# Attention units in another order: heads of token tiles 0 and 3 alternate, then tiles 1, 2 and the sample

## The chip, the cores and the metric

One core of a Trainium2 chip runs the whole program. The metric is device time in microseconds (us) of one execution. The core has a matrix engine (TensorE, PE in the profile, with its weight loads as PEld), a vector engine (VectorE, DVE), a scalar engine (ScalarE, ACT), GpSimd (POOL), and a queue that issues transfers (SyncE, SP). Each engine works through its own instructions in order; semaphores tie them together.

## The reference

Two layers of a streaming encoder run on 512 prompt tokens and 32 sample tokens (which see a cache of 512 past tokens). The change lies in layer 0's attention. It has 12 heads for every token:

- heads 0 to 3 are differential: two 64-wide score maps, each with bias, mask and softmax; the output is (map 0 minus lambda times map 1) times 128-wide values.

```
s = einsum('bqhcd,bkhcd->cbhqk', q, k) * HEAD_DIM ** -0.5
p = softmax(where(visible, s + bias, -inf));  a = p[0] - lam * p[1]
return einsum('bhqk,bkhe->bqhe', a, v)
```

- heads 4 to 11 have one map and 64-wide values: softmax(s + bias) times v.

Before it stand normalisation and the input projection, behind it an output projection, a mixture of experts, the second layer and a second mixture of experts.

## The kernel before, in words

Tokens are cut into five tiles: 0 to 3 are 128 prompt tokens each, 4 is the sample with 32. A unit of attention is one head of one tile, so there are 60 units. How many keys a unit sees depends on its tile (`width`, line 536): 128, 256, 384 and 512 keys for tiles 0 to 3, and 544 for the sample. The text calls heads 0 to 3 long heads (two maps) and heads 4 to 11 short heads (one map).

The list UNITS (line 517) sets the order in which all engines walk the units; in the kernel before it runs over tiles, and in each tile over heads. The loop is written out by hand for each engine and runs with a lead of three units:

- TensorE: in step i the scores of unit i+3 (line 583, into one of two score banks, after VectorE's add has emptied it), the turning of unit i's weights (line 597), and the value product of unit i-1 (line 615).
- VectorE: in step i the finish of unit i+1 (lines 705 to 712: reciprocal of the sums, and for a long head the difference of the two maps), the output copy of unit i-2 (lines 723 and 725), and the add of bias and the maximum for unit i+3 (lines 690 and 693).
- ScalarE: in step i the copy of unit i's turned weights (line 648), then the exponentials of unit i+3 (line 637).

Scores stand in a ring of eight slots (hT in the profile), the other buffers in two or four.

The bias table of the prompt is loaded at the start of the block in two transfers: the near part, the last 128 columns, is all that tile 0 needs (semaphore near_in); the far part has the other 512 columns (far_in). A third transfer brings the sample's table (bias_s_in). VectorE waits for far_in in front of the first unit that needs it, in add_and_max (line 678).

Of the kernel before, what the change touches and what calls it, by code (L numbers as in the profile page):

```python
# [511 lines left out]
def attention(g, a):  # L512
# [1 line left out]


    nc, I = g.nc, g.I
    UNITS = [(tt, h) for tt in range(5) for h in range(12)]
    N = len(UNITS)
    LEAD = 3
    SLOTS = KT  # L520
    with ExitStack() as c:
# [14 lines left out]
        def width(tt):  # L536
            return (tt + 1) * P if tt < 4 else T

        def maps(h):

            return [(h, 0), (h, 64)] if h < 4 else [(4 + (h - 4) // 2, 64 * ((h - 4) % 2))]

        def vcols(h):
            return (h * P, P) if h < 4 else (512 + (h - 4) * 64, 64)


        first, unit_of = [0], []
        for i, (tt, h) in enumerate(UNITS):
            first.append(first[-1] + len(maps(h)))
            unit_of += [i] * len(maps(h))  # L550

        with nc.Block() as block:
            @block.sync
            def _(sp):
                rows = g.bias_rows.tensor
                sp.dma_start(bias[:, :, 512:TW], bass.AP(rows, 512, [[1, P], [RELS, 12], [1, TW - 512]])
                             ).then_inc(near_in, 16)
                sp.dma_start(lamp[:], I["ab_lambda"].rearrange("a g d -> a (g d)").to_broadcast([P, 256]).rearrange(
                    "p (g d) -> p g d", g=4)).then_inc(lam_in, 16)
                sp.dma_start(bias[:, :, 0:512], bass.AP(rows, 0, [[1, P], [RELS, 12], [1, 512]])  # L560
                             ).then_inc(far_in, 16)
                sp.dma_start(bias_s[:], bass.AP(rows, P - TS, [[1, TS], [RELS, 12], [1, T]])
                             ).then_inc(bias_s_in, 16)
# [9 lines left out]
            def _(pe):  # L573
                def scores(i):
                    tt, h = UNITS[i]
                    t0, n = TILES[tt]
                    for m, (f, r) in enumerate(maps(h)):
                        s = first[i] + m
                        if s >= 2:
                            pe.wait_ge(add_done, s - 1)  # L580
                        keys = [(0, width(tt), a.kT)] if tt < 4 else [(0, PAST, a.ckT), (PAST, TS, a.kT)]
                        for k0, w, src in keys:
                            last = pe.matmul(g.ps[0:n, s % 2, k0:k0 + w], a.qT[r:r + 64, f, t0:t0 + n],
                                             src[r:r + 64, f, k0:k0 + w], start=True, stop=True)
                        last.then_inc(s_done, 1)

                def turn(i):
                    tt, h = UNITS[i]
                    n = TILES[tt][1]
                    pe.wait_ge(p_ready, i + 1)  # L590
                    if i >= 2:
                        pe.wait_ge(pt_out, i - 1)
                        if UNITS[i - 2][0] == 4:
                            pe.wait_ge(pt_out_half, UNITS[i - 2][1] + 1)
                    for b in range(-(-width(tt) // P)):
                        w = min(P, width(tt) - b * P)
                        last = pe.transpose(g.ps[0:w, 2, (i % 2) * 512 + b * n:(i % 2) * 512 + b * n + n],
                                            E[0:n, first[i] % SLOTS, b * P:b * P + w], g.ident[0:n, 0:n])
                    last.then_inc(pt_done, 1)
# [60 lines left out]
            @block.vector  # L660
            def _(dve):
                step = Chain(dve, vec)

                dve.wait_ge(lam_in, 16)
                for m in range(2):
                    step(dve.tensor_tensor(lpr[:, m], lamp[:, 2 * m], lamp[:, 2 * m + 1], ALU.mult))
                    dve.tensor_reduce(lamw[:, m:m + 1], lpr[:, m], AX, ALU.add).then_inc(lam_sum, 1)
                dve.wait_ge(lam_exp, 1)
                step(dve.tensor_tensor(lamw[:, 4:5], lamw[:, 3:4], lamw[:, 2:3], ALU.subtract))
                step(dve.tensor_scalar(lamw[:, 5:6], lamw[:, 4:5], -LAM_INIT, None, ALU.add))  # L670
                dve.wait_ge(masked, 1)

                def add_and_max(i):

                    tt, h = UNITS[i]
                    t0, n = TILES[tt]
                    w = width(tt)
                    if tt == 1:
                        dve.wait_ge(far_in, 16)
                    if tt == 4:  # L680
                        dve.wait_ge(bias_s_in, 16)
                    if i >= 4:
                        dve.wait_ge(exp_done, first[i - 3])
                    for m in range(len(maps(h))):
                        s = first[i] + m
                        dve.wait_ge(s_done, s + 1)
                        if s >= SLOTS:
                            dve.wait_ge(pt_done, unit_of[s - SLOTS] + 1)
                        b = bias[0:n, h, 512 - t0:512 - t0 + w] if tt < 4 else bias_s[:, h, :]
                        dve.tensor_tensor(E[0:n, s % SLOTS, 0:w], g.ps[0:n, s % 2, 0:w], b, ALU.add  # L690
                                          ).then_inc(add_done, 1)
                        dve.wait_ge(add_done, s + 1)
                        dve.tensor_reduce(neg[0:n, i % 4, m:m + 1], E[0:n, s % SLOTS, 0:w], AX, ALU.max,
                                          negate=True).then_inc(max_done, 1)

                def finish(i):
                    tt, h = UNITS[i]
                    n, w = TILES[tt][1], width(tt)
                    nm = len(maps(h))
                    dve.wait_ge(exp_done, first[i + 1])  # L700
                    if i >= 4:
                        dve.wait_ge(o_out, i - 3)
                    r = ri[0:n, i % 4, 0:nm]
                    if h >= 4:
                        dve.reciprocal(r, rs[0:n, i % 4, 0:nm]).then_inc(p_ready, 1)
                        return
                    step(dve.reciprocal(r, rs[0:n, i % 4, 0:nm]))

                    step(dve.tensor_tensor(ri[0:n, i % 4, 1:2], ri[0:n, i % 4, 1:2], lamw[0:n, 5:6], ALU.mult))
                    e0, e1 = E[0:n, first[i] % SLOTS, 0:w], E[0:n, (first[i] + 1) % SLOTS, 0:w]  # L710
                    step(dve.tensor_scalar(e1, e1, ri[0:n, i % 4, 1:2], None, ALU.mult))
                    dve.scalar_tensor_tensor(out=e0, in0=e0, scalar=ri[0:n, i % 4, 0:1], in1=e1,
                                             op0=ALU.mult, op1=ALU.add).then_inc(p_ready, 1)

                def out(i):
                    tt, h = UNITS[i]
                    n = TILES[tt][1]
                    c0, w = vcols(h)
                    dve.wait_ge(o_done, i + 1)
                    dve.wait_ge(p_ready, i + 1)  # L720
                    o = g.ps[0:n, 3, (i % 2) * 512:(i % 2) * 512 + w]
                    if h < 4:
                        dve.tensor_copy(a.otok[0:n, tt, c0:c0 + w], o).then_inc(o_out, 1)
                    else:
                        dve.tensor_scalar(a.otok[0:n, tt, c0:c0 + w], o, ri[0:n, i % 4, 0:1], None, ALU.mult
                                          ).then_inc(o_out, 1)

                for i in range(-LEAD, N + 2):
                    if 0 <= i + 1 < N:
                        finish(i + 1)  # L730
                    if 0 <= i - 2 < N:
                        out(i - 2)
                    if i + LEAD < N:
                        add_and_max(i + LEAD)
                dve.wait_ge(o_out, N)
# [1552 lines left out]
def program(nc, ins, outs):  # L2288
    g = Program(nc, ins, outs)
    with g.ctx:  # L2290
        setup(g)
        with ExitStack() as c:
# [27 lines left out]
            with ExitStack() as c2:  # L2320
                a.otok = g.sb("otok", [P, 5, D], c2)
                attention(g, a)
                a.oT = g.hT
                ab_merge(g, a)
# [43 lines left out]
```

## Time and profile before

| what | us |
|---|---|
| median of 3 runs (lowest 2909.89, highest 2913.87) | 2912.97 |
| the profiled execution | 2908.24 |
| its span, from the first to the last instruction | 2906.0 |
| TensorE busy | 2534.3 (87% of the span) |
| VectorE busy | 914.1 (31%) |
| ScalarE busy | 466.1 (16%) |
| mean granted TensorE clock | 0.895 of full speed |

The attention block lies between about 406 and 597 us from the span's start. All times in the text that look like 424 or 513.82 are us from the span's start. PEclk is the granted TensorE clock as a share of full speed: 1.00 is 2.4 GHz and 0.50 is 1.2 GHz.

### The profile page before, as it was taken

To read this page: it belongs to the slowest core of one execution; us is meant where nothing else is said; L and a number is where in the kernel's file an instruction comes from. 1 tells how busy PE (TensorE), PEld (TensorE's weight loads), DVE (VectorE), ACT (ScalarE), POOL (GpSimd) and SP (SyncE) were. 2 spreads that over 40 slices of the span, in tenths; PEclk is the share of its full clock that TensorE was granted. 3 is DMA by queue.
4 is the path that set the end of the run, shared out by engine and by line. 5 is a ranking of instruction groups with operands and counts; after the bars stand their busy time and mean duration, and the time that the engine had idled before them with its cause. 6 is when DMAs were issued, how large, how long until landed. Compare 5 with 4: busy or idle time off the path is not lost. (4 is left out here: it accounts for less than half of the span.)

```text
span 2906.0 us, 37737 instructions
## 1 busy us (share of the span) xinstructions
PE 2534.3 (87%) x14133; PEld 1817.4 (63%) x14133; DVE 914.1 (31%) x2127; ACT 466.1 (16%) x986; POOL 318.5 (11%) x368
## 2 busy tenths in 40 slices
PE   6979969987889999999953999787879999999972
PEld 3568446576666666666631776567666666666651
DVE  1145236734711111111136131443821111111118
ACT  0022024412011111111101121101101111111110
POOL 0000000000012222222210000000002222222210
PEclk8689965787889999999976999988889999999995
DMA  9841030011269999999955050021249999999956
GB/s 385 341 146 59 30 129 1 1 58 71 95 263 407 398 399 406 406 396 395 375 201 182 30 72 15 1 88 48 118 165 388 404 400 406 399 407 395 382 203 250
DMA packets 191656, 676.74 MB, mean 233 GB/s; under 512 B 50178, under 2 KB 57986, under 8 KB 154204
## 3 DMA queue, kind: packets, MB, share of 16 engines
q1 hardware_dynamic: 156924, 599.87, 53.9%
q0 software_dynamic: 33408, 73.61, 6.5%
q10 hardware_dynamic: 1248, 2.23, 0.2%
q8 instruction: 49, 0.80, 0.1%
q14 instruction: 27, 0.22, 0.0%
HBM read 649.18 MB, written 69.93 MB: 247 GB/s over the span
## 5 line engine op out<-in xcount | busy, mean ns | idle before, releaser
L1345 PE MATMUL ps<-hgTB,w 128*128 128x128 f32 x4608 | 537.4, 278 | 17.4 <-ACT hgTB L1415 7.1
L1345 PEld LDWEIGHTS ps<-hgTB,w 128*128 128x128 f32 x4608 | 523.9, 193 | 33.8 <-ACT hgTB L1415 28.4
L1367 PE MATMUL ps<-w,hgTS 128*64 128x256 f32 x2304 | 264.5, 382 | 0.0
L1357 PE MATMUL ps<-w,hidTB 128*128 128x512 f32 x576 | 259.3, 593 | 0.5 <-DVE hidTB L1485 0.5
L1367 PEld LDWEIGHTS ps<-w,hgTS 128*64 128x64 f32 x2304 | 159.0, 137 | 127.4 <-issue 54.6
L1485 DVE TENSOR_TENSOR hidTB<-ps,silB 128x256 f32<-128x256 f32 x72 | 30.6, 424 | 516.6 <-PE ps L1345 501.9
L1357 PEld LDWEIGHTS ps<-w,hidTB 128*128 128x128 f32 x576 | 103.8, 190 | 104.2 <-issue 104.2
L1383 PE MATMUL ps<-w,hidTS 128*64 128x512 f32 x576 | 139.5, 605 | 0.8 <-DVE hidTS L1505 0.8
L1293 POOL DMA_INDIRECT y_pairs<-yS,toS x72 | 73.0, 1014 | 606.8 <-DVE fromS L1468 594.6
L374 PE MATMUL ps<-hT,ring 128*128 128x272 f32 x512 | 121.7, 396 | 12.6 <-PEq L256 12.6
L1270 POOL DMA_INDIRECT hgB<-h_rows,fromB x74 | 75.9, 1025 | 503.1 <-DVE fromB L1463 250.5
L1570 PE MATMUL ps<-ident,yt 128*128 128x128 f32 (+1 forms) x80 | 17.9, 400 | 126.6 <-DVE yt L1584 126.6
L1491 DVE TENSOR_SCALAR yB<-ps,gateB 128x512 f32<-128x512 f32 x72 | 54.0, 750 | 211.9 <-PE ps L1357 211.9
L1743 PE MATMUL ps<-hT,ring 128*128 128x272 f32 x512 | 120.6, 397 | 0.0
L374 PEld LDWEIGHTS ps<-hT,ring 128*128 128x128 f32 x512 | 98.2, 192 | 33.8 <-issue 13.4
L1743 PEld LDWEIGHTS ps<-hT,ring 128*128 128x128 f32 x512 | 97.9, 192 | 22.1 <-issue 1.9
L1415 ACT ACTIVATE hgTB<-ps 128x512 f32<-128x512 f32 x148 | 80.6, 595 | 178.7 <-PE ps L1326 178.7
L1420 ACT ACTIVATE hgTS<-ps 128x512 f32<-128x512 f32 x72 | 43.1, 598 | 402.2 <-PE ps L1334 402.2
L1326 PE MATMUL ps<-ident,hgB 128*128 128x128 f32 x592 | 82.6, 283 | 24.9 <-DMA hgB<-h_rows,fromB 24.9
L1326 PEld LDWEIGHTS ps<-ident,hgB 128*128 128x128 f32 x592 | 64.9, 143 | 53.2 <-issue 27.7
L1498 DVE SCALAR_TENSOR_TENSOR hidS<-ps,gateS,silS 128x128 f32<-128x128 f32 x72 | 25.2, 350 | 228.5 <-ACT silS L1430 228.5
L1570 PEld LDWEIGHTS ps<-ident,yt 128*128 128x128 f32 (+1 forms) x80 | 14.5, 215 | 131.0 <-DVE yt L1584 131.0
(375 smaller groups left out, 3222.5 us busy)
## 6 DMA issues: line engine op xcount, KB each, us to landing
w<-in_exp_w_dram SPq DMA_DIRECT2D x432, 1024.0 KB, 15.5
slab<-in_w_mod_dram SPq DMA_DIRECT2D x12, 4096.0 KB, 24.6
yt<-y_pairs SPq DMA_DIRECT2D x8, 4096.0 KB, 15.0
ring<-in_ab_w_in_dram SPq DMA_DIRECT2D x6, 2048.0 KB, 9.0
ring<-in_c_w_in_dram SPq DMA_DIRECT2D x4, 2048.0 KB, 11.0
w<-in_ab_w_out_dram SPq DMA_DIRECT2D x1, 4096.0 KB, 13.2
h_rows<-htok SPq DMA_DIRECT2D x8, 512.0 KB, 2.6
w<-in_c_w_out_dram SPq DMA_DIRECT2D x1, 4096.0 KB, 13.7
```

The source lines that it names most:

```text
L374: last = pe.matmul(g.ps[:, i % 2, c0:c0 + m], ring[:, n % 2, k, j * P:(j + 1) * P], g.hT[:, k, t0:t0 + m], start=(k == 0), stop=(k == KT - 1))
L1270: pool.indirect_dma_start(hgB[:], None, rows, bass.IndirectOffsetOnAxis(fromB[:], 0), bounds_check=T - 1, oob_is_err=False).then_inc(gotB, 16)
L1293: pool.indirect_dma_start(half_pairs, bass.IndirectOffsetOnAxis(toS[:], 0), yS[:], None, bounds_check=16 * PAIR_ROWS - 1, oob_is_err=False ...
L1326: last = pe.transpose(flat(TURN[half])[:, j * P:(j + 1) * P], hgB[:, k * P:(k + 1) * P], g.ident[:])
L1345: last = pe.matmul(flat(bank)[:, m * P:(m + 1) * P], w13[0][b][:, a, k, m * P:(m + 1) * P], hgTB[:, k, :], start=(k == 0), stop=(k == KT - 1))
L1357: last = pe.matmul(flat(Y[half]), hidTB[:, k, :], w2[0][b][:, k, half * 512:half * 512 + 512], start=(k == 0), stop=(k == 1))
L1367: last = pe.matmul(flat(UPS)[f * SMALL:(f + 1) * SMALL, 0:2 * P].rearrange("p (a n) -> p a n", a=2), hgTS[:, k % 4, k // 4, :], w13[1][b][ ...
L1383: last = pe.matmul(flat(YS)[f * SMALL:(f + 1) * SMALL, :], hidTS[:, k, :], w2[1][b][:, k, f * 512:(f + 1) * 512], start=(k == 0), stop=(k ...
L1415: act.activation(hgTB[:, half * 4:half * 4 + 4, :], flat(TURN[half]).rearrange("p (k t) -> p k t", k=4), ACT.Copy).then_inc(hgtB, 1)
L1420: act.activation(hgTS[:], flat(TURN[0]).rearrange("p (j c t) -> p j c t", j=4, c=2), ACT.Copy).then_inc(hgtS, 1)
L1491: dve.tensor_scalar(yB[:, 512:1024], flat(Y[1]), gateB[:], None, ALU.mult).then_inc(yB_dve, 1)
L1743: last = pe.matmul(g.ps[:, i % 2, c0:c0 + m], ring[:, n % 2, k, j * P:(j + 1) * P], g.hT[:, k, t0:t0 + m], start=(k == 0), stop=(k == KT - 1))
```

## The change

The order of the units is another, and the wait for the far bias stands in front of every unit of a tile other than 0, not of tile 1 alone (tile 3 now comes first).

```diff
-    UNITS = [(tt, h) for tt in range(5) for h in range(12)]
+    UNITS = [(tt, h) for h in range(12) for tt in (0, 3)] + [(tt, h) for h in range(12) for tt in (1, 2, 4)]
...
                     w = width(tt)
-                    if tt == 1:
+                    if tt > 0:
                         dve.wait_ge(far_in, 16)
```

The first 24 units are head 0 of tiles 0 and 3, head 1 of tiles 0 and 3, and so on to head 11: eight long units, then sixteen short ones. The other 36 are head 0 of tiles 1, 2 and the sample, and so on: twelve long, then twenty-four short.

## Rows read from the trace of the kernel before

**Rows 1.** The page: the TensorE clock in 40 equal slices, tenths.

```profile
PEclk8689965787889999999976999988889999999995
```

**Rows 2.** Busy time by stretch: start:end, length, engines, granted clock, DMA share, GB/s.

```profile
492.00:502.00 10.00, 10.00 (x33) 6.76 (x31) 4.16 (x12) 3.53 (x9) 0.00 (x0) 0.50 0.00 1
...
507.00:512.00 5.00, 5.00 (x25) 3.11 (x23) 4.86 (x10) 3.43 (x8) 0.00 (x0) 0.95 0.00 0
512.00:522.00 10.00, 8.17 (x40) 4.70 (x39) 9.54 (x23) 5.37 (x13) 0.00 (x0) 1.00 0.00 0
532.00:542.00 10.00, 10.00 (x64) 6.79 (x63) 6.52 (x17) 5.67 (x13) 0.00 (x0) 1.00 0.00 0
...
550.00:553.00 3.00, 2.73 (x17) 1.77 (x15) 2.86 (x8) 2.00 (x6) 0.00 (x0) 0.81 0.02 5
...
570.00:590.00 20.00, 20.00 (x99) 10.84 (x97) 8.82 (x20) 5.78 (x20) 0.00 (x0) 0.50 0.01 2
```

**Rows 3.** Timeline of TensorE, tile 2's short heads and tile 3's first scores.

```profile
493.61 1.65 PE L583 MATMUL ps<-kT,qT 64*128 64x384 f32 x2
495.19 0.90 PE L597 MATMUL ps<-ident,hT 128*128 128x128 f32 x3
495.88 1.38 PE L615 MATMUL ps<-v,PT 128*128 128x64 f32 x6
497.19 1.65 PE L583 MATMUL ps<-kT,qT 64*128 64x384 f32 x2
...
504.35 2.08 PE L583 MATMUL ps<-kT,qT 64*128 64x512 f32 x4
506.36 0.90 PE L597 MATMUL ps<-ident,hT 128*128 128x128 f32 x3
```

**Rows 4.** By stretch: one short-head step of tiles 0, 1, 2, 3, sample.

```profile
427.54:428.99 1.45, 1.45 (x7) 1.11 (x6) 0.92 (x6) 0.77 (x4) 0.00 (x0) 0.50 0.00 0
457.08:459.60 2.52, 2.52 (x10) 1.75 (x9) 1.20 (x4) 0.99 (x4) 0.00 (x0) 0.50 0.00 0
497.19:500.77 3.58, 3.58 (x13) 2.39 (x12) 1.46 (x4) 1.18 (x5) 0.00 (x0) 0.50 0.00 0
534.63:537.11 2.48, 2.48 (x15) 1.66 (x15) 1.63 (x5) 1.41 (x3) 0.00 (x0) 1.00 0.00 0
577.72:581.62 3.90, 3.90 (x20) 2.04 (x19) 1.76 (x4) 1.18 (x5) 0.00 (x0) 0.50 0.00 2
```

**Rows 5.** By stretch: one long-head step of VectorE, tiles 0, 1, 2, 3, sample.

```profile
417.52:419.53 2.01, 1.67 (x5) 1.18 (x5) 1.83 (x9) 0.99 (x4) 0.00 (x0) 0.50 1.04 381
438.17:441.11 2.94, 2.73 (x9) 1.60 (x9) 2.77 (x10) 1.46 (x5) 0.00 (x0) 0.50 0.00 0
470.48:474.15 3.67, 3.67 (x12) 2.24 (x11) 3.50 (x10) 1.80 (x5) 0.00 (x0) 0.50 0.00 0
513.82:518.22 4.40, 3.45 (x14) 1.73 (x14) 4.22 (x10) 2.23 (x5) 0.00 (x0) 1.00 0.00 0
548.43:552.96 4.53, 3.63 (x20) 1.97 (x18) 4.36 (x11) 2.03 (x6) 0.00 (x0) 0.88 0.01 4
```

**Rows 6.** DMA issues from 385 to 640 us: the far bias, KB, us to landing.

```profile
bias<-bias_rows SPq DMA_DIRECT2D x1, 3072.0 KB, 16.5
```

**Rows 7.** Timeline of SP: the issue of the far bias.

```profile
407.31 0.42 SPq L560 DMA_DIRECT2D bias<-bias_rows  x1
```

**Rows 8.** Timeline of VectorE: first adds of units 0 and 1, a copy, last copy.

```profile
414.32 0.29 DVE L690 TENSOR_TENSOR hT<-ps,bias 128x128 f32<-128x128 f32 x1
...
415.49 0.29 DVE L690 TENSOR_TENSOR hT<-ps,bias 128x128 f32<-128x128 f32 x1
...
423.04 0.28 DVE L723 COPY otok<-ps 128x128 f32<-128x128 f32 x1
423.24 0.28 DVE L690 TENSOR_TENSOR hT<-ps,bias 128x128 f32<-128x128 f32 x1
...
596.74 0.27 DVE L725 TENSOR_SCALAR otok<-ps,ri 32x64 f32<-32x64 f32 x1 [1.07 <-PE ps L615]
```

## The prediction

> **What bounds the kernel now.** Read the page's clock row first: over the whole run the granted TensorE clock goes up and down stage by stage, and slices six and seven, which hold the attention block, are among the lowest [rows 1]. The change touches nothing outside that block, so the next view is the busy time and the clock by stretch inside it [rows 2]. From 492 to 502 (tile 2's short heads) and from 570 to 590 (the sample's) TensorE is busy for the whole stretch at a granted clock of 0.50, that is 1.2 GHz, while VectorE is busy for 4.2 of 10 and 8.8 of 20 us: TensorE at the lower level is the bound. Only from 507, when tile 3's long heads (two maps each) reach it, does it get 2.4 GHz (0.95, then 1.00); it keeps it through tile 3's short heads, and loses it between 550 and 553, in the sample's long heads. There, and in tile 3's long heads, VectorE is the bound (9.54 of 10 us) and TensorE has gaps (8.17 of 10).
>
> Next, one step of the loop on TensorE, as the timeline shows it [rows 3]: the scores of unit i+3, the turning of unit i, the value product of unit i-1, then the next scores. A tile-2 short head takes 497.19 - 493.61 = 3.58 us. The same cut for each kind of short head gives the step times [rows 4], and the same for VectorE's long-head steps (add and maximum twice, the differential finish, the copy of an output) [rows 5].
>
> The last piece is the start. The block's first add is at 414.32 [rows 8]. The far part of the bias, 3 MB, is issued at 407.31 [rows 7] and lands 16.5 us later [rows 6], at 423.8. Now nobody waits for it, since tile 0 needs only the near part and tile 1 comes ten microseconds later.
>
> **The change part by part.** No instruction is added or removed: 60 units, each with the same products, adds and copies. What moves is their order, and with it four things.
>
> The wait. Unit 1 is now a head of tile 3, which needs the far bias. VectorE works through its queue in order, so behind that wait stand unit 0's finish and all later adds; ScalarE's exponentials and TensorE's later scores (two score banks) wait for those. Nothing covers it: VectorE adds unit 0 (1.0 us; before, unit 1's add began 1.17 after unit 0's, 415.49 against 414.32 [rows 8]) and stands until 423.8. It is 9.5 us from the first add, of which that one add is kept. Bounds: 0 if the transfer came early, 9.5 if it is late as in the row; I take the row. The sample's bias, issued right behind, was needed after 540 and is now needed some fifty microseconds after the start; its transfer is queued with the far one, so it costs nothing. SP issues the same four transfers in the same order.
>
> Long heads of tiles 0 and 3. VectorE per unit: tile 0 2.01 us [rows 5] and the output copy of 0.20 (423.04 to 423.24) [rows 8], 2.21; tile 3 4.40 [rows 5]; the pair 6.61, four pairs 26.4 us. TensorE at 1.2 GHz needs for a pair at least what the short heads need (6.13, next paragraph), so over nine tenths of VectorE's time; at 2.4 GHz about half. The stage takes 26.4 us at either clock.
>
> Short heads of tiles 0 and 3. TensorE at 2.4 GHz: tile 3 2.48 [rows 4]. At 1.2 GHz tile 3 is not in the trace; I build it from the pieces of [rows 3]: scores 2.01 (504.35 to 506.36; two maps run there side by side, and a single map of tile 2 takes 1.58, as much as its width asks), turning 0.69 x 4/3 = 0.92, values 1.31 x 8/6 = 1.75, together 4.68. From below it is bounded by 2.48, from above by 3.58 x 4/3 = 4.77; I take 4.68, nearest to the upper row. Tile 0 at 1.2 GHz takes 1.45; at 2.4 GHz, not in the trace, it lies between half of that, 0.73, and 1.45; I take tile 3's ratio, 2.48/4.68 = 0.53, so 0.77. A pair is 3.25 us or 6.13, eight pairs 26.0 or 49.0. VectorE's busy time in a pair is 1.63 + 0.92 = 2.55 [rows 4], under both, so TensorE sets the pace.
>
> Long heads of tiles 1, 2 and the sample. VectorE: 2.94 + 3.67 + 4.53 = 11.14 [rows 5], four times 44.6 us. Tile 2's step shows TensorE full beside VectorE at 1.2 GHz (3.67 of 3.67), so at the low clock the stage can be a little longer; that is in the next estimate.
>
> Short heads of tiles 1, 2 and the sample. At 1.2 GHz 2.52 + 3.58 + 3.90 = 10.0 [rows 4], eight times 80.0. At 2.4 GHz by the same ratio 5.3, eight times 42.5 (bounds 40.0 and 80.0).
>
> To this come some 3 us at the changes of stage (an estimate, a little under one low-clock step of tile 2, 3.58: the value products of long heads, one to three steps behind, run inside the first short steps), 2 where the clock is high.
>
> Everything therefore hangs on the clock in the two short-head stages. What the rows show of it: short heads never raised it, though TensorE was busy without a gap (492 to 502, 570 to 590); tile 3's short heads kept it once it was there (532 to 542); tile 3's long heads raised it (507) and kept it with gaps (512 to 522); the sample's long heads lost it (550 to 553) [rows 2]. So a short-head stage keeps the clock with which it begins. In the new order a long head of tile 3 comes every second unit from the start, so I expect 2.4 GHz some steps after 424. But at 2.4 GHz tile 0's light units leave TensorE idle for half the pair, more than in 512 to 522, so it may be lost and won again; I put 2 in 3 on its being high when the short heads begin. In the second half only long heads of tiles 1, 2 and the sample come before the short ones: two of these never raised the clock and the third lost it. I put 1 in 3 on high there.
>
> The Trainium skill ("TensorE: Matmul & The Clock Gate", section "What's actually happening") says that the slow clock is the default and that sustained matmul activity releases it. By that alone every short-head stage, being busy without gaps, would go to 2.4 GHz; the row from 492 to 502 (10.00 of 10.00 us busy, 0.50) does not agree. By the rule the sum is the one of the first rival below, by the rows the one that I forecast.
>
> The forecast: high in the first short stage, low in the second. The end of the last output copy is 423.8 - 1.0 + 26.4 + 26.0 + 44.6 + 80.0 + 3 = 602.8 us, against 596.74 + 0.27 = 597.0 now [rows 8]: 5.8 later. What follows (the output projection, whose weights load only after this block, then the experts) waits for all of this block and shifts with it. The profiled execution took 2908.24, with a span of 2906.0; so 2914. The median of the runs shown is 2912.97, 4.7 above that execution; against it the forecast is no change that can be told.
>
> **The rivals.** (1) High in both short stages, which is also where the skill's rule leads: 423.8 - 1.0 + 26.4 + 26.0 + 44.6 + 42.5 + 2 = 564.3, 32.7 earlier, 2875.5. For it: the wider mix of tiles 1, 2 and the sample brings long score products every step, and tile 2's fill TensorE. Against it: tile 2's did so before without raising the clock [rows 5]. (2) Low in both: tile 0's gaps cost the clock just before the short heads begin, and tile 3's short heads, which now have 2.4 GHz, take 4.68 instead of 2.48. The end is 423.8 - 1.0 + 26.4 + 49.0 + 44.6 + 80.0 + 3 = 625.8, 28.8 later, 2937: slower. It decides from the point where the last long head of tile 3 leaves TensorE. For it: before, a stage of long heads with gaps did lose the clock (550 to 553). Against it: that was the sample, and tile 3's held it. (3) Low first, high second: 423.8 - 1.0 + 26.4 + 49.0 + 44.6 + 42.5 + 3 = 588.3, 8.7 earlier, 2899.5.
>
> **How the numbers follow.** With 2 in 3 and 1 in 3, rounded: forecast 0.43, rival one 0.24, rival two 0.22, rival three 0.11. About 0.2%, 5.8 us, is what a measurement of this kernel can tell from no change. Faster: rivals one and three, and a part of the forecast's case in which the clock falls only inside the second short stage (0.05): 0.40. Slower: rival two, and 0.14 of the forecast's case, since it lies 5.8 above the profiled execution and the runs lie above that: 0.36. Same: 0.24. The range goes from a little under rival one to rival two, 2872 to 2938; the forecast's own is 2905 to 2922.
>
> **What would show it.** Right: VectorE's second unit starts near 423.8 with the wait before it put down to the far bias; the clock rises before 445; the steps of tile 3's short heads at 2.48 and those of tile 2 at 3.58; the last copy near 603. Wrong: a clock of 0.50 from 450 to 500 (rival two), 1.00 from 520 on (rival one), long-head pairs that are well over 6.61 on VectorE, or a far bias that lands sooner.

## The result and the profile after

The changed kernel took 2875.77 us (median of four executions, 2873.59 to 2920.13) against 2912.79 (four, 2909.89 to 2913.87): 0.987 of the time, with an interval from 0.985 to 0.989. One execution, 2920.13, had a mean granted clock of 0.895 where the others had 0.909 to 0.913, and is left out of that ratio. The profiled execution took 2874.14 with a span of 2871.9, so 34.1 us less than the one of before. That is the first rival's time (2875.5), not the forecast's (2914).

The clock row of the page of the changed kernel, to be read beside [rows 1]:

```profile
PEclk8689978997899999999967999887889999999995
```

Slices six to eight read 7, 8, 9 where they read 6, 5, 7. Now the block by stretch, in the columns of [rows 2], and after the "..." one pair of short heads of tiles 0 and 3 and one triple of tiles 1, 2 and the sample, in the columns of [rows 4]:

```profile
424.00:434.00 10.00, 8.36 (x21) 4.23 (x20) 9.37 (x30) 5.07 (x16) 0.00 (x0) 0.50 0.02 5
434.00:444.00 10.00, 8.76 (x44) 5.86 (x42) 9.50 (x27) 4.75 (x14) 0.00 (x0) 0.92 0.00 0
...
474.00:480.00 6.00, 4.61 (x28) 3.06 (x29) 5.76 (x14) 3.27 (x11) 0.00 (x0) 1.00 0.00 0
480.00:492.00 12.00, 12.00 (x46) 8.04 (x46) 11.37 (x31) 6.21 (x18) 0.00 (x0) 0.50 0.01 2
494.00:514.00 20.00, 17.40 (x94) 9.59 (x94) 19.06 (x49) 9.85 (x30) 0.00 (x0) 1.00 0.00 1
514.00:560.00 46.00, 45.20 (x300) 28.56 (x298) 35.46 (x102) 25.07 (x81) 0.00 (x0) 1.00 0.00 1
...
455.46:458.79 3.33, 3.33 (x21) 2.31 (x20) 2.48 (x9) 1.96 (x7) 0.00 (x0) 1.00 0.03 7
530.59:536.32 5.73, 5.73 (x40) 3.63 (x39) 4.21 (x13) 3.25 (x10) 0.00 (x0) 1.00 0.01 3
```

The clock rises in the first long stage (0.92 between 434 and 444), stays up through the short heads of tiles 0 and 3, falls at 480 in the long heads of tiles 1, 2 and the sample, comes back at 494 while those long heads still run, and stays at 1.00 through all twenty-four short heads behind them. Two things are worth reading twice. VectorE is nearly full on both sides of 494 (11.37 of 12 us, 19.06 of 20): the long stage costs the same at either clock. And TensorE is full while the clock is low (12.00 of 12) and has gaps while it is high (17.40 of 20): the busy share doesn't tell which level is granted.

VectorE's timeline: the first add of unit 0, of unit 1, of the first short stage, of the second long stage, of the second short stage, and the last copy (before: [rows 8]).

```profile
414.20 0.29 DVE L690 TENSOR_TENSOR hT<-ps,bias 128x128 f32<-128x128 f32 x1
...
421.52 0.69 DVE L690 TENSOR_TENSOR hT<-ps,bias 128x512 f32<-128x512 f32 x1 [6.20 <-DMA bias<-bias_rows]
...
444.74 0.28 DVE L690 TENSOR_TENSOR hT<-ps,bias 128x128 f32<-128x128 f32 x1
...
471.81 0.43 DVE L690 TENSOR_TENSOR hT<-ps,bias 128x256 f32<-128x256 f32 x1
...
514.81 0.41 DVE L690 TENSOR_TENSOR hT<-ps,bias 128x256 f32<-128x256 f32 x1
...
563.72 0.27 DVE L725 TENSOR_SCALAR otok<-ps,ri 32x64 f32<-32x64 f32 x1 [0.51 <-PE ps L615]
```

The far bias among the DMA issues of the changed kernel (KB, us to landing; before: [rows 6]):

```profile
bias<-bias_rows SPq DMA_DIRECT2D x1, 3072.0 KB, 14.4
```

The last copy ends at 564.0 instead of 597.0. The block gives 33.0 of the 34.1 us; what follows shifts with it, to within 1.1 us.

### The profile page after: what moved, and what is told of

It reads as the page before. It is cut to its first block and busy times, and to the rows that moved or that the text cites. A ratio compares the mean times of both kernels' runs of the same rounds, so it can differ in the third digit from the quotient of the medians.

```text
span 2871.9 us, 37761 instructions
## 1 busy us (share of the span) xinstructions
PE 2492.5 (87%) x14133; PEld 1790.3 (62%) x14133; DVE 912.0 (32%) x2127; ACT 462.8 (16%) x986; POOL 317.6 (11%) x368
```

## The experiments

The theory after the result: the whole gain is the clock of the second short stage, and it comes from the second half of the new order, the alternation of tiles 1, 2 and the sample, which brings the clock back inside the long heads. The rivals: the first half brings it (the clock raised early is what lasts), the short heads raise it by themselves once they are mixed, or it is no matter of the order but of chance between executions.

### One half of the change at a time

The first half alone, with tiles 1, 2 and the sample in the old order:

```diff
-    UNITS = [(tt, h) for h in range(12) for tt in (0, 3)] + [(tt, h) for h in range(12) for tt in (1, 2, 4)]
+    UNITS = [(tt, h) for h in range(12) for tt in (0, 3)] + [(tt, h) for tt in (1, 2, 4) for h in range(12)]
```

> Only the first part of the change: tiles 0 and 3 alternate, then tiles 1, 2 and the sample one after the other as before. Theory (the gain is TensorE's clock in the second short-head stage, which the alternation of tiles 1, 2 and the sample brings): tile 1's long heads, alone, leave the clock to fall, and the short heads of tiles 1, 2 and the sample run at 1.2 GHz with steps of 2.5, 3.6 and 3.9 us; about 2911. If the clock holds through tiles 1 and 2, 2888. Rival (the alternation of 0 and 3 evens out VectorE and TensorE and brings the gain by itself): close to the changed kernel, 2876.

It took 2910.78, a ratio of 1.000 [0.999, 1.002]. By stretch:

```profile
444.00:474.00 30.00, 28.82 (x166) 20.05 (x168) 23.99 (x77) 17.39 (x54) 0.00 (x0) 1.00 0.00 1
474.00:484.00 10.00, 8.96 (x40) 6.08 (x39) 9.41 (x32) 5.55 (x18) 0.00 (x0) 0.74 0.01 2
...
494.00:544.00 50.00, 50.00 (x158) 31.90 (x158) 28.75 (x79) 19.58 (x53) 0.00 (x0) 0.50 0.00 1
544.00:554.00 10.00, 8.55 (x48) 4.65 (x47) 9.59 (x19) 5.67 (x13) 0.00 (x0) 1.00 0.00 0
```

The first half does what the forecast gave it: 2.4 GHz until 474. But tile 3's short heads had that clock before too, so only tile 0's small units gain, 0.6 us each (the changed kernel's pair of 3.33 less tile 3's 2.48 leaves 0.85, where [rows 4] have 1.45), 4.8 for eight; the wait for the far bias costs 6.2. These two terms give 1.4 us; the block is 4.9 longer than before (187.6 from the first add to the end of the last copy, 182.7 before), and the rest was not followed up. In tile 1's long heads the clock falls, and it stays low for 50 us. The sample's first long heads raise it once more (1.00 from 544 to 554) and the later ones lose it: here the tile that lost the clock in the kernel before also wins it, for 10 us.

The second half alone, tiles 0 and 3 each as a whole ahead of it:

```diff
-    UNITS = [(tt, h) for h in range(12) for tt in (0, 3)] + [(tt, h) for h in range(12) for tt in (1, 2, 4)]
+    UNITS = [(tt, h) for tt in (0, 3) for h in range(12)] + [(tt, h) for h in range(12) for tt in (1, 2, 4)]
```

> Only the second part: tile 0, then tile 3, each whole, then tiles 1, 2 and the sample alternate. No wait for the far bias. Theory: the second short-head stage runs at 2.4 GHz, a step triple takes 5.3 us; the first part ends about as early as in the changed kernel (tile 0 18.7 us from 414, tile 3 36), so 2874. Rival (alternation of 0 and 3): 2890 to 2911.

It took 2877.37 (median of ten; six lie between 2873.17 and 2878.77, four between 2900.95 and 2907.66), a ratio of 0.993 [0.990, 0.997]. The profiled execution, 2873.84, by stretch:

```profile
444.00:454.00 10.00, 10.00 (x31) 5.61 (x30) 9.57 (x23) 4.45 (x10) 0.00 (x0) 0.56 0.00 1
454.00:474.00 20.00, 20.00 (x123) 13.88 (x123) 13.88 (x36) 12.13 (x27) 0.00 (x0) 1.00 0.00 1
...
504.00:514.00 10.00, 10.00 (x49) 5.88 (x47) 9.04 (x23) 4.88 (x14) 0.00 (x0) 0.66 0.01 2
514.00:524.00 10.00, 9.71 (x58) 5.71 (x56) 8.61 (x27) 5.24 (x18) 0.00 (x0) 1.00 0.00 1
```

Tile 3 raises the clock as it did before, it goes up and down in the long heads, and it is up at 514, when the short ones begin. Its last copy ends at 564.0, as with the whole change. So the second half carries the gain, and the first adds nothing to be measured. That four of ten executions stay near 2904 says that the same program can end on either side; where those lose the clock is not shown, since their traces were not taken.

### The old order with a burst of dense products

Six 128x384 products whose results nobody reads stand ahead of the third short head of tile 1, and six ahead of the sample's (the wait for the far bias is written as in the changed kernel):

```diff
+                def dense(i, n):
+                    s = first[i]
+                    if s >= 2:
+                        pe.wait_ge(add_done, s - 1)
+                    for _ in range(n):
+                        pe.matmul(g.ps[:, s % 2, 0:384], g.ident[:], a.kT[:, 0, 0:384], start=True, stop=True)
...
+                    if i + LEAD in (12 * 1 + 6, 12 * 4 + 6):
+                        dense(i + LEAD, 6)
```

> The order of the kernel before; added are six 128x384 products of no use on TensorE, twice, ahead of the third short head of tile 1 and of the sample. Theory (the clock alone): the first burst costs 4 to 7 us and raises the clock, tile 1's other short heads then take 1.3 us instead of 2.5 and tile 2's 1.9 instead of 3.6, and after the second burst the sample's 2.1 instead of 3.9; 16 to 25 us faster than before, 2888 to 2897. Rival (order, evenness of the engines): the bursts only cost, 8 to 14 us slower than before, 2921 to 2927.

It took 2894.86, a ratio of 0.996 [0.995, 0.997]. The clock ahead of and behind the first burst, and behind the second, by stretch:

```profile
444.00:447.00 3.00, 3.00 (x11) 2.13 (x11) 2.86 (x10) 1.15 (x4) 0.00 (x0) 0.50 0.00 0
...
453.00:463.00 10.00, 9.95 (x58) 6.84 (x58) 7.72 (x27) 6.30 (x19) 0.00 (x0) 1.00 0.01 2
...
564.00:584.00 20.00, 19.83 (x168) 12.16 (x167) 10.89 (x28) 7.96 (x30) 0.00 (x0) 1.00 0.00 1
```

TensorE's timeline from the first burst on, with the scores of two steps behind it (each product stands as two MATMULs):

```profile
447.01 5.34 PE L624 MATMUL ps<-kT,ident 128*128 128x384 f32 x12
452.29 0.70 PE L583 MATMUL ps<-kT,qT 64*128 64x256 f32 x2
...
453.73 0.70 PE L583 MATMUL ps<-kT,qT 64*128 64x256 f32 x2
```

A step of tile 1's short heads takes 1.44 us behind the burst, 2.52 without it [rows 4]: the same products, in the old order, at the other clock. Tile 2's short heads stay at 1.2 GHz (its long heads lose the clock near 470), and the sample's run at 2.4 behind the second burst. So the gain is the clock's, not the order's as such, and this part of it can be bought without the order.

### The changed order with a pause ahead of the second short stage

A chain of 24 memsets on GpSimd, started when 36 units are through, holds TensorE at step 37:

```diff
+                pool.wait_ge(o_done, 36)
+                for k in range(24):
+                    pool.memset(idle[:], 0.0).then_inc(pause, 1)
+                    pool.wait_ge(pause, k + 1)
...
+                    if i == 37:
+                        pe.wait_ge(pause, 24)
```

> The changed kernel, with a pause: TensorE waits at the beginning of the second short-head stage for a chain of fills on GpSimd, some 8 us. Theory (a short-head stage keeps the clock with which it begins): the clock falls in the pause and the 20 short heads behind it run at 1.2 GHz, 33 us more on top of the pause; 2917. Rival (the order gives the gain whatever the clock): the pause alone, 2884.

It took 2921.76, a ratio of 1.005 [1.003, 1.007]. By stretch:

```profile
514.00:524.00 10.00, 6.34 (x38) 3.68 (x37) 7.37 (x22) 4.17 (x15) 2.40 (x8) 1.00 0.00 1
524.00:534.00 10.00, 3.96 (x10) 2.13 (x11) 1.47 (x4) 1.20 (x3) 5.07 (x17) 0.52 0.00 0
...
544.00:574.00 30.00, 30.00 (x113) 17.99 (x112) 12.64 (x34) 9.29 (x30) 0.00 (x0) 0.50 0.00 1
574.00:604.00 30.00, 30.00 (x123) 19.18 (x122) 11.90 (x34) 10.03 (x31) 0.00 (x0) 0.50 0.00 1
```

The pause itself is 8.91 us of idle TensorE, but the kernel ends 46.0 us after the median of the changed one: the same short heads, in the same order, now run at 1.2 GHz to the end. By the two traces the last copy ends 42.2 us later (606.2, changed kernel 564.0); less the pause that is 33.3 us for the low clock, where 33 were expected. The other 4.5 of the 46.7 us between the spans lie behind the block and are not explained. In the 60 us from 544 on TensorE has no gap, and the clock doesn't come back. This refutes the rival that the mixed short heads raise the clock: once it is low they leave it low, and in the changed kernel they kept it. The Trainium skill ("TensorE: Matmul & The Clock Gate", section "What's actually happening") says that the slow clock is the default and that activity releases it; 60.00 us busy of 60 at 0.50 do not agree, and the measurement decides. The rule led to the right time before the result, but it would have the clock rise in the short heads, and it rose ahead of them.

### The changed kernel once more

No edit.

> The changed kernel again, on the chip of the three others of this call, for the spread of its executions. Theory (the state of the clock at the beginning of each short-head stage decides, and it is won or lost from one execution to the next): times in groups, most near 2875, some 20 to 45 us above. Rival (the order has one fixed effect): all within some 5 us of 2875.

Twelve executions: seven from 2871.80 to 2880.06 with a mean granted clock of 0.909 to 0.913, and five from 2902.24 to 2917.45 with 0.894 to 0.900; a ratio of 0.994 [0.990, 0.997], without the 2917.45. The changed kernel does not always get its gain: in a part of its executions the mean clock is close to that of the kernel before (0.890 to 0.896 in the seventeen executions beside these). The execution of 2920.13 above, with 0.895, looks like one of them. Where in the block those lose the clock was not profiled. Chance between executions alone is not the cause of the gain all the same: of the 66 executions of the kernel before that were timed, none is under 2902.

### The changed order with dense products

One 128x384 product (the helper above) ahead of the scores of some units:

```diff
+                    if 2 <= i + LEAD <= 10 or 24 <= i + LEAD <= 38:
+                        dense(i + LEAD, 1)
```

> The changed kernel with one 128x384 product of no use on TensorE ahead of the scores of units 2 to 10 and 24 to 38, in the long-head stages, where VectorE sets the pace. Theory: TensorE's gaps are filled, the clock is at 2.4 GHz when both short-head stages begin, in every execution: all near 2873 to 2882, no execution near 2900 or above. Rival (the clock's fall is not decided by what TensorE does in the long-head stages): the same groups as the changed kernel, and 5 us or more on top.

Six executions from 2874.33 to 2887.10, median 2880.57, a ratio of 0.991 [0.989, 0.992]. From 427 on:

```profile
427.00:572.00 145.00, 134.61 (x766) 81.53 (x766) 118.68 (x332) 75.53 (x227) 0.00 (x0) 0.98 0.00 1
```

The clock is up for practically the whole block, and none of the six lies near 2900. But the block takes 153.8 us from the first add (416.38) to the end of the last copy (570.17), 4.0 more than the changed kernel's 149.8: the 24 products take 23.0 us of TensorE, and part of it isn't covered. It also begins 2.2 us later, though nothing ahead of it was edited, which stays unexplained (the shorter form below begins 2.0 us later).

A shorter form has them ahead of units 28 to 38 alone:

```diff
+                    if 28 <= i + LEAD <= 38:
+                        dense(i + LEAD, 1)
```

> The changed kernel with one dense 128x384 product ahead of the scores of units 28 to 38 alone (the late long heads of tiles 1, 2 and the sample and the first short ones), eleven in place of the twenty-four of the earlier kernel with dense products. Theory: the products come where VectorE sets the pace, so they cost nothing, and they make sure that the clock is back before the short heads begin: 2870 to 2878, and no execution above 2890. Rival: the changed kernel's late executions lose the clock somewhere else, at the fall near 480 and earlier; then some executions still lie near 2910.

Median 2880.80, five executions from 2879.75 to 2881.30 and one of 2900.86; a ratio of 0.991 [0.988, 0.994]. Both halves of the expectation are missed: the products aren't free (152.5 us from the first add, at 416.18, to the end of the last copy) and don't make it certain. By the medians no version with dense products beats the changed kernel's better executions. Whether they make bad ones rarer is not shown: none of six and one of six against five of twelve is a hint.

### Long and short heads of one tile mixed

If long heads win the clock and short ones only keep it, one long head could stand ahead of every two short ones. The order is tile 0's long heads, then tile 3 (with tile 0's short heads between), 2, the sample and 1. The count for a buffer that the sample's units share, which was the head's number, becomes a list (nth). Once with dense products at the start and in the long heads of the sample and tile 1, once without:

```diff
+    def group(tt, short0):
+        out = []
+        for h in range(4):
+            out += [(tt, h), (tt, 4 + 2 * h)] + ([(0, 4 + 2 * h)] if short0 else []) + [(tt, 5 + 2 * h)] + (
+                [(0, 5 + 2 * h)] if short0 else [])
+        return out
+    UNITS = [(0, h) for h in range(4)] + group(3, True) + group(2, False) + group(4, False) + group(1, False)
...
+                    if i + LEAD == 0:
+                        dense(0, 6)
+                    elif i + LEAD < 7 or (i + LEAD < N and UNITS[i + LEAD][0] in (1, 4) and UNITS[i + LEAD][1] < 4):
+                        dense(i + LEAD, 1)
```

> Another order: tile 0's four long heads first (the far bias has time to land), then within a tile one long head and two short heads in turn (tile 3 with tile 0's short heads, then tile 2, the sample, tile 1); six useless products in the idle time at the start and one ahead of the first six units' scores and of the long heads of the sample and tile 1. Theory: VectorE's long heads and TensorE's short heads, each the bound of a stage of its own in the changed kernel (71 and 69 us), run beside each other; the block ends near 545 instead of 564 if the clock stays high, so 2856. If the clock falls, TensorE's 200 us at 1.2 GHz bound it: 2930. Rival (waits between the engines, not their busy time, set the stages): no better than 2874.

> The same mixed order without any useless product. Theory: tile 0's long heads leave the clock low, and a mix of one long and two short heads does not raise it, so a part or all of the block runs at 1.2 GHz: 2880 to 2930, in most executions well above the mixed order with the products. Rival (the order's evenness is what counts, not the clock): as that one, 2856.

With them 2884.92, a ratio of 0.992 [0.990, 0.994]; without 2893.30, 0.995 [0.993, 0.996]. The first, by stretch:

```profile
434.00:464.00 30.00, 28.54 (x128) 19.28 (x127) 21.58 (x57) 14.15 (x38) 0.00 (x0) 0.77 0.00 1
...
484.00:514.00 30.00, 30.00 (x99) 18.91 (x97) 16.54 (x45) 11.00 (x28) 0.00 (x0) 0.50 0.00 1
514.00:574.00 60.00, 56.82 (x393) 35.11 (x387) 52.62 (x144) 32.77 (x104) 0.00 (x0) 1.00 0.01 1
```

and the second:

```profile
484.00:504.00 20.00, 20.00 (x115) 13.10 (x114) 19.12 (x53) 13.28 (x36) 0.00 (x0) 1.00 0.01 2
...
514.00:534.00 20.00, 20.00 (x100) 10.79 (x100) 12.57 (x28) 6.46 (x23) 0.00 (x0) 0.50 0.00 1
```

The hope of 2856 rested on one long head in three holding the clock. In tile 3's stretch it comes and goes (0.77), and tile 2's stretch (484 to 514 in the first) runs at 0.50, where no dense product stands, while in the second kernel it has 1.00 for nearly all of the same work (484 to 504), and falls to 0.50 in the sample's stretch (514 to 534). So the second kernel's time lies where it was expected, but not for the reason given: the mix did raise the clock without a dense product. Where the clock is up, the mix is quick; it isn't held.

### Which part of the second half wins the clock

Two orders of the second half keep the long heads ahead but take the alternation away, in whole or in part. In the first, the twelve long heads go tile by tile, and the twenty-four short ones too:

```diff
-    UNITS = [(tt, h) for h in range(12) for tt in (0, 3)] + [(tt, h) for h in range(12) for tt in (1, 2, 4)]
+    UNITS = [(tt, h) for h in range(12) for tt in (0, 3)]
+    UNITS += [(tt, h) for tt in (1, 2, 4) for h in range(4)] + [(tt, h) for tt in (1, 2, 4) for h in range(4, 12)]
```

> Second half in another order: the twelve long heads of tiles 1, 2 and the sample still stand together, but tile by tile, and the twenty-four short ones behind them too. Theory A: what raises the clock in the second half is that long heads follow one another for some 45 us, whichever tile they are of, where before no tile had more than four in a row. Then the clock falls near 480, is back before the short heads begin, and the time is 2874 to 2882. Rival B: it takes the alternation, a head of tile 2 and one of the sample in every three steps. Then the clock stays at 1.2 GHz or falls again in the sample's four heads, the short stage takes some 80 us in place of 46, and the time is 2905 to 2918.

It took 2914.06, a ratio of 1.001 [1.000, 1.002]. By stretch:

```profile
488.00:500.00 12.00, 9.37 (x42) 4.53 (x41) 11.45 (x29) 6.20 (x16) 0.00 (x0) 1.00 0.00 0
500.00:502.00 2.00, 2.00 (x9) 1.31 (x10) 1.90 (x6) 1.11 (x5) 0.00 (x0) 0.77 0.01 4
...
504.00:514.00 10.00, 8.09 (x51) 4.92 (x49) 9.62 (x21) 4.72 (x13) 0.00 (x0) 0.98 0.01 2
516.00:594.00 78.00, 78.00 (x279) 47.25 (x278) 35.30 (x96) 25.59 (x76) 0.00 (x0) 0.50 0.00 1
```

Here tile 2's long heads do raise the clock, between 488 and 500. It falls near 501, comes back near 504, and is lost for good in the last of the sample's, near 515, as it was at 550 to 553 before [rows 2]; 78 us of short heads follow at 0.50. What differs from the changed kernel is the loss, not the rise. All ten executions lie between 2910.90 and 2917.54. The last copy ends at 602.5, where the forecast has 602.8.

In the second, tile 1 goes through all its heads, then tiles 2 and the sample alternate:

```diff
+    UNITS += [(1, h) for h in range(12)] + [(tt, h) for h in range(12) for tt in (2, 4)]
```

> Tile 1 goes through all its heads behind tiles 0 and 3, then tiles 2 and the sample alternate head by head: eight long heads together, some 33 us, then sixteen short. Tile 1's short heads run at 1.2 GHz (2.52 us each, 20 us in place of about 11), as in the kernel with only the first half of the change. Theory A: 33 us of long heads raise the clock as 45 us do, the sixteen short heads take some 31 us, and the time is 2880 to 2892. Rival B (three tiles must alternate): the clock stays at 1.2 GHz in the sixteen short heads, 60 us, and the time is 2905 to 2920.

Ten executions from 2883.72 to 2910.84, median 2905.06, a ratio of 0.996 [0.993, 0.998]. The profiled one (2908.62), by stretch:

```profile
526.00:544.00 18.00, 17.21 (x103) 9.76 (x103) 16.80 (x44) 9.00 (x27) 0.00 (x0) 1.00 0.00 1
...
546.00:594.00 48.00, 48.00 (x207) 29.48 (x206) 18.82 (x48) 14.43 (x43) 0.00 (x0) 0.50 0.00 1
```

The long heads of the two tiles raise the clock, and the short heads begin with it: their first scores are issued at 532.4 and the last long value product ends at 542.9. Between 544 and 546, in nothing but short heads, it falls (0.92 of that stretch, 0.50 from 546). So theory A was right on the rise and wrong on the time, which is rival B's, and with tile 1's short heads missing from the mix the others did not keep the clock in this execution. Four of the ten (2883.72 to 2894.81) lie well below the rest, at clocks of 0.900 to 0.907.

## Why the prediction was wrong, by its steps

**The step that failed** is the clock of the second short stage: "In the second half only long heads of tiles 1, 2 and the sample come before the short ones: two of these never raised the clock and the third lost it. I put 1 in 3 on high there." The term that followed is 80.0 us; in the changed kernel the eight triples ran at 1.00 and took 5.73 each, 45.8 us, close to the 42.5 that stands beside it. I judged the alternation by what each tile had done alone, with at most four long heads in a row and its own short heads behind them. In the mixture the clock came back after 14 us, in the long heads, and nothing lost it before the short heads began. The second half alone shows this in another kernel; the order by tile shows how near the other outcome was, since there tile 2's long heads raised it and the sample's lost it again, and the time is the forecast's (2914). Shown is that without the alternation of all three tiles, and without dense products, no trace kept the high clock through the short heads of these tiles, and that with the alternation most executions have the better time; why it keeps the clock where the sample alone loses it, and what decides between two executions of one program, is not.

**The chance.** The forecast's working was sound up to that choice, and its other branch came out within 2 us. Of 26 executions of the kernels that have the alternation (four, ten and twelve), sixteen lie between 2871 and 2881 and ten between 2900 and 2921. The three that were profiled are of the first group. If the time tells the clock of the second short stage in the others too, it is high in about three of five executions, where I had 1 in 3, and the forecast's 2914 lies among the rest. Which side a median of four falls on is then in part luck. The chances themselves are a little off their own working: 2 in 3 and 1 in 3 give 0.44 and 0.22 for the forecast and the first rival, not 0.43 and 0.24. And the block, from 406 to 597, lies in slices six to nine of [rows 1], not in six and seven alone.

**The start** was right in kind and large by 2.3 us: VectorE stands for the far bias, 6.20 us, and goes on at 421.5. The transfer took 14.4 us, not 16.5. It was bounded from both sides, but the row of before did not belong to the new order. The landing goes with what runs beside it: 14.4 to 14.9 us in the eight traces in which unit 1 is of tile 3 and VectorE stands waiting, 16.1 to 16.5 in the five in which tile 0's heads go on. The mixed order without dense products, which begins with tile 0's four long heads:

```profile
bias<-bias_rows SPq DMA_DIRECT2D x1, 3072.0 KB, 16.4
```

Why the transfer is longer beside tile 0's heads is not shown.

**The clock of the first half** was right: up before 445, kept to 474, as the 2 in 3 had it. The trace of the first half alone agrees, and its time is that of before.

**The stages.** A pair of long heads takes 6.53 and 6.64 us on VectorE (adds at 427.76, 434.29 and 440.93), predicted 6.61; a triple 11.12 (481.42 to 492.54), predicted 11.14, in the same kernel while the clock changes. A pair of short heads takes 3.33, predicted 3.25. A triple takes 5.73, predicted 5.3: the ratio of 0.53 between the clocks was taken from tile 3, with a built term for the low clock. Behind the bursts tile 1's step takes 1.39 (455.17 to 456.56), 0.55 of [rows 4], and the sample's 2.21 (573.41 to 575.62), 0.57; eight triples are 3.3 us more. At the low clock it takes 10.3 in the kernel with the pause (530.04 to 540.34), predicted 10.0. That the first rival's 564.3 met 564.0 is therefore partly luck. From first add to first add, against that sum, the start is 2.3 us shorter and the two long stages together 3.8 (their last value products run inside the short stages), and the two short stages with the changes of stage are 5.8 longer (76.3 for 70.5).

**Short heads keep the clock with which they begin**: this held in the changed kernel, and with the pause from the other side. It failed when only tile 2 and the sample alternated, so it is no rule.

**The rivals.** The first is what happened, by its number and by half of its mechanism: what it had for it, the wider mix, is what the runs show, while the rule that short heads release the clock by themselves fell with the pause. The kernel with the pause and the order by tile are no cases of the second rival but of the forecast's own branch, high first and low second: the one with a pause of 8.91 us in it, 2921.76, the other without, 2914.06. So the forecast's price for the low clock was right. In no trace of the new order was the first short stage low, so rivals two and three were not met.

## What to carry to other kernels

Where TensorE bounds a stage, look at the granted clock of that stage before counting its products, and at what ran just ahead of it: the order of the work can halve or double that clock without changing one instruction. Don't judge a mixture by what each of its parts did alone, and when a term hangs on the clock, put both values into the sum and say which is the coin toss. Time such a kernel more than three times: a gain that hangs on the clock can show as two groups of times.

## What the runs showed of the hardware that was not expected

The same products in the same order ran for 46 us at 2.4 GHz, 45.20 us busy (514 to 560, the changed kernel), and for 60 us at 1.2 GHz without a gap (544 to 604, with the pause). During a burst of 5.34 us of dense products in the old order the clock rose from 0.50 (444 to 447) to 1.00 (453 to 463). The far bias, 3 MB, landed after 14.4 to 14.9 us in eight kernels and after 16.1 to 16.5 in five, with the same transfers issued in the same order; the two groups differ in whether tile 0's heads went on beside it.
